# A two-block transformer on one core: the root of the new residual from three sums, and the residual normalised and transposed in quarters

**Trace summary.** The page is one execution under the profiler, slowest core; times in us unless marked ns, Lnnn a source line. Parts: engine busy times, 40 slices in busy tenths (PEclk is TensorE's granted clock), DMA queues, the critical chain, the costliest instruction groups (busy, mean ns, idle before and its releaser), DMA issues.

```text
span 3142.0 us, 43169 instructions
## 1 busy us (share of the span) xinstructions
PE 3007.2 (96%) x18049; PEld 2598.5 (83%) x18049; DVE 1831.4 (58%) x1758; ACT 1244.9 (40%) x1152; POOL 324.9 (10%) x463
## 2 busy tenths in 40 slices
PE   8899999996999999999698999998999999999998
PEld 3588777874999999888577888876888999999886
DVE  1476777787677775554545436664555555555444
ACT  0143545333444444344423333343344443434433
POOL 1000000001000000000103916640000000000000
PEclk9899999997999999999798999998999999999999
DMA  9777777894666655565435662224654555555564
GB/s 362 278 277 265 275 289 283 298 370 179 226 229 241 227 206 185 220 221 204 159 140 181 213 214 90 78 82 177 236 193 175 200 188 195 192 192 209 203 213 172
DMA packets 110393, 670.62 MB, mean 213 GB/s; under 512 B 23520, under 2 KB 25712, under 8 KB 33328
## 3 DMA queue, kind: packets, MB, share of 16 engines
q1 hardware_dynamic: 101584, 626.96, 55.2%
q0 software_dynamic: 8688, 41.93, 3.6%
HBM read 651.44 MB, written 17.40 MB: 213 GB/s over the span
## 4 chain that ended last, share of the span: by engine, by line
PE 90%; DVE 5%; DMA 2%; ACT 1%; issue 1%; SPq 0%; POOL 0%; DVEq 0%; POOLq 0%; ACTq 0%
PE acc L1852 27%; PE acc L1854 27%; PE acc L1853 27%; PE ms L1924 3%; PE tp L1899 1%; DVE w_lo L1154 1%; DMA w_raw<-w_stream 1%; DVE mod_sum L1229 1%; PE ms L2284 1%; PE acc L2313 0%; PE acc L2323 0%; DVE y L1195 0%; DMA w_raw<-ada_stream 0%; DMA ada<-ada_stream 0%; PE ms L2283 0%
## 5 line engine op out<-in xcount | busy, mean ns | idle before, releaser
L1154 DVE TENSOR_TENSOR w_lo<-w_raw,w_hi 128x2048 fp32r<-128x2048 f32 x484 | 1110.1, 2302 | 777.8 <-ACT w_hi L757 758.3
L757 ACT ACTIVATE w_hi<-w_raw 128x2048 fp32r<-128x2048 f32 x484 | 922.3, 1914 | 999.6 <-DMA w_raw<-w_stream 997.3
L1852 PE MATMUL acc<-h2T_hi,w_lo 128*128 128x256 f32 x2816 | 782.6, 278 | 1.6 <-DVE h2T_lo L1168 1.6
L1853 PE MATMUL acc<-h2T_lo,w_hi 128*128 128x256 f32 x2816 | 782.0, 278 | 0.0
L1854 PE MATMUL acc<-h2T_hi,w_hi 128*128 128x256 f32 x2816 | 781.9, 278 | 0.0
L1853 PEld LDWEIGHTS acc<-h2T_lo,w_hi 128*128 128x128 f32 x2816 | 530.8, 189 | 0.0
L1854 PEld LDWEIGHTS acc<-h2T_hi,w_hi 128*128 128x128 f32 x2816 | 530.3, 188 | 0.0
L1852 PEld LDWEIGHTS acc<-h2T_hi,w_lo 128*128 128x128 f32 x2816 | 528.5, 188 | 1.9 <-issue 1.8
L1852 PE MATMUL acc<-w_hi,hid_lo 128*128 128x512 f32 x704 | 274.7, 390 | 4.4 <-DVE w_lo L1154 4.4
L1853 PE MATMUL acc<-w_lo,hid_hi 128*128 128x512 f32 x704 | 274.5, 390 | 0.0
L1854 PE MATMUL acc<-w_hi,hid_hi 128*128 128x512 f32 x704 | 274.4, 390 | 0.0
(11 more groups left out here) (507 smaller groups left out, 3964.4 us busy)
## 6 DMA issues: line engine op xcount, KB each, us to landing
w_raw<-w_stream SPq DMA_DIRECT2D x484, 1024.0 KB, 4.8
ada<-ada_stream SPq DMA_DIRECT2D x64, 1024.0 KB, 6.9
w_raw<-ada_stream SPq DMA_DIRECT2D x32, 1024.0 KB, 5.8
g_dram<-gates_out SPq DMA_DIRECT2D x12, 512.0 KB, 7.1
gates_in<-g_dram POOLq DMA_DIRECT2D x12, 512.0 KB, 6.0
bias_rows<-b_in POOLq DMA_DIRECT2D x18, 256.0 KB, 6.2
x_res<-x POOLq DMA_DIRECT2D x2, 2048.0 KB, 13.3
g_dram<-gate_stage SPq DMA_DIRECT2D x8, 512.0 KB, 6.1
```

The source lines that it names most:

```text
L757: sc.activation(whi[:, s % 4], raw[:, s % 4], ACT.Copy).then_inc(hi_made, 1)
L1154: v.tensor_tensor(wlo[:, s % 4], raw[:, s % 4], whi[:, s % 4].bitcast(F32), ALU.subtract).then_inc(lo_made, 1)
L1852: mm(o, sl, mh, start=start, stop=False, skip_group_check=share)
L1853: mm(o, sh, ml, start=False, stop=False, skip_group_check=share)
```

**Old kernel.**

| what | before |
|---|---|
| median of three runs | 3143.05 us |
| the profiled execution, its span | 3143.77 us, 3142.0 us |
| PE busy | 3007.2 us (96%) |
| DVE busy | 1831.4 us (58%) |
| ACT busy | 1244.9 us (40%) |
| POOL busy | 324.9 us (10%) |
| low part of a weight slot, DVE L1154, one | 2302 ns, 484 of them |
| high part of a weight slot, ACT L757, one | 1914 ns, 484 of them |
| modulation product, DVE L1229, one of four for a group | 751 ns, 240 of them |
| PE's longest waits from 640 to 1720 us, both at a first transpose | 25.9 and 22.8 us |

**Computes.**

```python
def rms_norm(x, g):                      # x / sqrt(mean(x*x) + EPS) * g
...
        x = x + gt1 * rms_norm(y, g_post_mix[l])
        h = rms_norm(x, g_pre_ffn[l]) * (1.0 + sc2) + sh2
        y = conv_ffn(h, ...)
        x = x + gt2 * rms_norm(y, g_post_ffn[l])
...
    h = jnp.concatenate([meta, x], axis=1)
        n = rms_norm_2(h, norm_mix[l])
        z = n @ w_in[l]
        q_lat, kv_lat, k_r, u, gates = jnp.split(z, [OFF_Q, OFF_KV, OFF_KR, OFF_U], axis=-1)
```

**Modification.** At each of the two seams, with y the product's result, g its gain row and x the old residual, three sums for each row are kept for each chunk of 512 columns: x·(y g), (y g)·(y g) and x·x. With r1 the root over y, GpSimd forms the second root's mean square as xx + 2 r1 xy + r1² aa, without reading the new residual. The residual is written, scaled by r2, transposed and split in quarters. In the next stage's first chunk, group g waits for quarter g alone. The gain of the second norm (and the shift) is applied as columns after the transpose, so the row forms of `g_pre_ffn`, `mod[3]`, `mod[4]` and `norm_mix` are no longer fetched. The meta rows are normalised and transposed during the down product. The small product for the rotary key columns now comes behind the first chunk of the second block instead of ahead of it.

```diff
@@ gpsimd
+            def roots(so_far, sums, w, n):
...
+                add(r1, r1, q[:, :, 3])
+                root(r1, r1)
+                pool.wait_ge(sem("gained"), 8 * n)
+                add(xy, xy, sums[:, 0, :, 3])
+                add(xy, xy, xy)
+                pool.wait_ge(sem("sums"), 3 * n + 1)
+                add(aa, aa, sums[:, 1, :, 3])
+                mul(aa, aa, r1)
+                add(aa, aa, xy)
+                mul(aa, aa, r1)
+                add(aa, aa, xx_)
+                chain(g.tensor_scalar(aa, aa, 0.0, None, ALU.max))
+                root(r2, aa)
...
-            fetch("rows3", rowG2[:], bc(a["g_pre_ffn"]))
-            fetch("rows3", rowC2[:], bc(mod[3]))
...
-            fetch("rows3", rowS2[:], bc(mod[4]))
@@ scalar
-            chunk_squares(y1, 3, CH_OUT1 + 4)
-            tile_squares(junk2, "x1")
-            turns_hi(h2T[0], KD)
+            bank_squares(3, g0 + G_OUT1)
+            gain_squares(y1, sums1, 3, 4)
+            act.sem_inc(sem("sums"), 1)
+            split()
+            act.wait_ge(sem("mod_cols"), 3)
+            normed(y1, 0, 1, R_OUT1 + 1)
+            normed(y1, 1, 2, R_OUT1 + 1)
+            hi_mod(0)
+            normed(y1, 2, 3, R_OUT1 + 1)
+            hi_mod(1)
+            split()
+            normed(y1, 3, 4, R_OUT1 + 1)
+            hi_mod(2)
+            hi_mod(3)
@@ vector
+            def gained(y, n, row):
...
+                v.tensor_tensor(cols(y, n), b[:], row[:, n * C:(n + 1) * C].unsqueeze(1).to_broadcast([P, TT, C]),
+                                ALU.mult).then_inc(sem("gained"), 1)
...
+            def products(y, sums, n, count):
...
+                for t in range(TT):
+                    chain(v.scalar_tensor_tensor(prodj, cols(y, n)[:, t], 1.0, cols(x, n)[:, t], ALU.mult, ALU.mult,
+                                                 accum_out=sums[:, 0, t, n:n + 1]))
...
-                b = finish(0)
-                v.tensor_copy(cols(y1, n), b[:]).then_inc(acc_free, 1)
...
-            post(y1, rowA2, "x1")
...
-            turns_lo(h2T, KD)
+                dve.wait_ge(sem("ysq"), n + 1)
+                gained(y1, n, rowA2)
+                products(y1, sums1, n, n + 1)
+            rstd_wait()
+            norms.add()
+            x_new(y1, 0)
+            x_new(y1, 1)
+            split()
+            lo_mod(0)
+            x_new(y1, 2)
+            lo_mod(1)
+            split()
+            x_new(y1, 3)
+            lo_mod(2)
+            lo_mod(3)
@@ tensor
-            pe.wait_ge(sem("h2"), 1)
-            turns(y1, KD)
-            turned()
...
+            def quarters(y, count):
+
+                r = []
+
+                def ahead(g):
+                    for n in ((0, 1), (2,), (3,), ())[g]:
+                        pe.wait_ge(sem("x_normed"), count + n + 1)
+                        r.append(quarter(y, n))
+                    copied(r[g])
+                    copied(r[g] + 1)
+
+                return ahead
...
-            up_pairs(1)
+            cols_chunk(h2T, quarters(y1, 0))
+            cols_chunk(h2T)
...
+            rows_chunk(nT, TT, [4] * 4, META, ahead=quarters(y2, 4))
+            pe.wait_ge(sem("in2_lo"), 2)
             for k in range(KD):
                 ins = three(ms[1][0:ROPE, 0:L], krwh[:, k], krwl[:, k], nT[0][:, k], nT[1][:, k], k == 0, k == KD - 1)
             ins.then_inc(sem("kr"), 1)
```

More of the change, by code:

```diff
@@ L54 @@
 CH_DOWN1 = 18 + 12 + 4 + FC
-SSQ_LAT = 2 + 2 + 3 + 1
+SSQ_LAT = 4
 CH_DOWN2 = CH_DOWN1 + 4 + 4 + 8 + 4 + 8 + 4 + FC
 CH_OUT2 = CH_DOWN2 - FC - 4
-NORMS_META, NORMS_X3 = 6, 12
+R_OUT1, R_META, R_DOWN1, NORMS_X3 = 3, 5, 6, 10
 BRANCH = 6
@@ L216, in block_program @@
         rowA2, rowB2 = u("rowA2", [P, D], 0), u("rowB2", [P, D], 8)
-        rowS2, rowG2, rowC2 = u("rowS2", [P, D], 72), u("rowG2", [P, D], 80), u("rowC2", [P, D], 32)
+        scol2 = u("scale_cols2", [P, 2, KD], 72)
+        sums1 = u("sums1", [P, 3, TT, 4], 72.25)
+        work1 = u("root_tmp1", [P, 2, 2 * TT], 72.5)
+        modt2 = u("mod_tmp2", [P, 2, S], 74)
         h2T = [u("h2T_hi", [P, KD, S], -B64, F32R), u("h2T_lo", [P, KD, S], 16 - B64, F32R)]
@@ L304, in block_program @@
         sqj = brow[:, 0]
-        gcol = mcol[:, 0:KD]
+        gcol, gmix = mcol[:, 0:KD], mcol[:, KD:2 * KD]
+        prodj = brow[:, 1]
+        wflat = wconv[:].rearrange("p a b c -> p (a b c)")
+        metaT = wflat[:, 0:KD * META].rearrange("p (k s) -> p k s", s=META)
+        sums2 = wflat[:, 256:280].rearrange("p (i t c) -> p i t c", i=3, c=4)
+        work2 = wflat[:, 280:288].rearrange("p (i t) -> p i t", i=2)
         rrow = wconv[:].rearrange("p a b c -> p (a b c)")[:, 0:S]
         modr1 = wconv[0:2 * D // P].rearrange("p a b c -> p (a b c)")[:, 0:P]
-        modr2 = wconv[0:D // P].rearrange("p a b c -> p (a b c)")[:, P:2 * P]
         zc = brow[:].rearrange("p a b -> p (a b)").rearrange("p (f s) -> p f s", f=4)
@@ L546, in _, with root @@
             fetch("rows2", rowB2[:], bc(a["g_post_mix"]))
+            fetch("cols", scol2[:, 1], a["g_pre_ffn"])
+            def roots(so_far, sums, w, n):
+                q = ssq[:].rearrange("p (t c) -> p t c", c=4)
+                r1, r2 = rstd[:, 0:2], rstd[:, 2:4]
+                add, mul = (lambda o, a_, b_: chain(g.tensor_tensor(o, a_, b_, ALU.add))), (lambda o, a_, b_: chain(g.tensor_tensor(o, a_, b_, ALU.mult)))
+                def root(o, src):
+                    chain(g.tensor_scalar(o, src, 1.0 / D, EPS, ALU.mult, ALU.add))
+                    chain(g.tensor_tensor(o, o, mhalf[:, 0:2], ALU.pow))
+                    pool.sem_inc(sem("rstd"), 1)
+                xx_, xy, aa = w[:, 0, 0:2], w[:, 0, 2:4], w[:, 1, 0:2]
+                pool.wait_ge(sem("ysq"), so_far + 2)
+                add(r1, q[:, :, 0], q[:, :, 1])
+                pool.wait_ge(sem("ysq"), so_far + 3)
+                add(r1, r1, q[:, :, 2])
+                pool.wait_ge(sem("sums"), 3 * n)
+                pool.wait_ge(sem("gained"), 8 * n - 2)
+                for i, o in ((0, xy), (1, aa), (2, xx_)):
+                    add(o, sums[:, i, :, 0], sums[:, i, :, 1])
+                    add(o, o, sums[:, i, :, 2])
+                add(xx_, xx_, sums[:, 2, :, 3])
+                pool.wait_ge(sem("ysq"), so_far + 4)
+                add(r1, r1, q[:, :, 3])
[11 more added lines that the diff above has]
+                root(r2, aa)
@@ L554, in _ @@
[L554 to L558, removed]
             pool.wait_ge(pe_used, G_IN1 + G_MERGE + G_OUT1 + G_UP)
@@ L561, in _ @@
             fetch("rows4", rowB3[:], bc(a["g_post_ffn"]))
+            fetch("cols", gmix, a["norm_mix"])
             pool.wait_ge(sem("row4"), 1)
-            fetch("rows5", rowB3[:], bc(a["norm_mix"]))
-            pool.wait_ge(pe_used, G_IN1 + G_MERGE + G_OUT1 + G_UP + G_DOWN)
-            fetch("rows5", nmeta[:], a["meta"])
-            fetch("krw", krw[:], a["w_kr"])
[L568 to L572, removed]
+            fetch("rows4", nmeta[:], a["meta"])
+            pool.wait_ge(sem("ssq"), norms.n + 1)
+            norms.add()
+            mr = rstd[:META, 4:5]
+            chain(g.tensor_tensor(mr, rsum[:META, 0:1], rsum[:META, 1:2], ALU.add))
+            chain(g.tensor_tensor(mr, mr, rsum[:META, 2:3], ALU.add))
+            chain(g.tensor_tensor(mr, mr, rsum[:META, 3:4], ALU.add))
+            chain(g.tensor_scalar(mr, mr, 1.0 / D, EPS, ALU.mult, ALU.add))
+            chain(g.tensor_tensor(mr, mr, mhalf[:META, 0:1], ALU.pow))
+            pool.sem_inc(sem("rstd"), 1)
+            roots(4, sums2, work2, 2)
+            fetch("krw", krw[:], a["w_kr"])
+            fetch("krw", rope[:], a["rope"])
+            pool.wait_ge(sem("x_new"), 8)
             pool.dma_start(a["x_dram"], x[:]).then_inc(sem("x_saved"), 16)
-            pool.wait_ge(sem("nT"), 1)
+            pool.wait_ge(sem("in2_lo"), 1)
             fetch("kr", grow2[:, 0], bc(a["norm_q"]))
@@ L886, in chunk_squares, with square, bank_squares @@
                 act.sem_inc(sem("ysq"), 1)
-            def tile_squares(junk, name):
+            def square(src, dst):
+                chain(sc.activation(sqj[:], src, ACT.Square, accum_out=dst))
+            def bank_squares(n, ready):
+                act.wait_ge(pe_used, ready)
                 for t in range(TT):
-                    act.wait_ge(sem(name), t + 1)
-                    squares(lambda k: x[:, t], lambda k: junk[:], P, (t,), True)
-                    act.sem_inc(sem("ssq"), 1)
@@ L895, in _, with gain_squares @@
-            for n in range(3):
-                to(G_IN1 + G_MERGE + 4 * n + 6)
-                chunk_squares(y1, n, CH_OUT1 + n + 1)
-            to(G_IN1 + G_MERGE + G_OUT1 + 1)
-            chunk_squares(y1, 3, CH_OUT1 + 4)
-            tile_squares(junk2, "x1")
-            turns_hi(h2T[0], KD)
+                    square(bank(n)[:, t], ssq[:, t * 4 + n:t * 4 + n + 1])
+                act.sem_inc(sem("ysq"), 1)
+            def gain_squares(y, sums, n, ready):
```

(266 more changed lines are left out.)

25 lines of the change are left out of this document (10 added, 15 removed).

**Effect.** The edit hardly moved the run time (-0.39%).

Measured were 3130.79 us (median of 9 runs, 3127.43 to 3138.11) against 3143.37 us for the kernel before (median of 9, 3140.66 to 3151.51). The ratio is 0.9961, with a 95% interval of 0.9950 to 0.9972. That is 12.6 us less, where 35 us less had been forecast, and outside the forecast range.

A forecast was written before the change was run, and what follows sets the result against it. TensorE was taken to bound the kernel, idle at the seams while VectorE works through the residual. 3143 - 16 (first seam) - 20 (second seam) + 2 (losses) = 3109, likeliest 3108 us, range 3093 to 3122.

The forecast's parts named there:

- TensorE has slack enough for the sums in the down product: Down product: TensorE has enough slack to take the added sums; no cost was put there.
- A loss of 2 us: Out product: VectorE gets about 1.6 us of products per chunk and waits earlier for its gain row; 2 us lost in all.
- the row fetches which vanish relieve the DMA engines: Out product: the row fetches that vanish relieve a DMA share of 0.89; no separate time was given.
- 16 us were forecast: First seam: the first chunk ends some 43 us behind the seam, against 59, so 16 us gained.
- 15 us to the first group of matmuls: At the seam, what stays up to the first group: sums 5, second root 3, normalising a quarter 1, two quarters 6 us.
- 28 us for the chunk behind it: First chunk after the seam: four groups, some 22 us of matmuls at full clock, take about 28, held up by quarters.
- the root over the new residual: At the seam: the second root takes 3 us of the 15 us ahead of the first group.
- What follows the root up to the first group: At the seam: normalising one quarter takes 1 us, then turning and splitting two quarters 6 us.
- 20 us were forecast: Second seam: 69 us becomes 43 plus about 6 for the key product, so 20 us gained.
- The key product behind the first chunk: Second seam: the key product adds about 6 us to the 43 us.

**Why the prediction was wrong.**

**The main cause.** The change gained 31.2 us at the two seams and lost 16.5 us in the two products ahead of them, 12.6 of these in the first block's down product (258.2 us instead of 245.6). There the new sums tie the engines to one another. VectorE multiplies a finished chunk by its gain row and releases it only after ScalarE has squared it, and ScalarE had been given two weight splits (its rounding of a weight slot to the high part) to do first. The second of them needs a slot that is loaded only when the chunk is finished. VectorE stood still for 7.0 to 7.3 us at the end of each of the first three chunks, TensorE then waited 2.6, 1.4 and 2.7 us, and its granted clock dipped to a mean of 0.96 in the 40 us around the first and the last of these waits. With the squares merely moved ahead of those two splits, and nothing left out, the down product took 247.1 us and the kernel 3123.1 us (0.9932 of the kernel before, against 0.9961).

**The step that failed.** The prediction said that TensorE has slack enough for the sums in the down product, and put no cost there; it cost 12.6 us. As a statement on load it holds: VectorE is about half busy there, and with the order mended the same sums cost 1.5 us in the whole product (247.1 us instead of 245.6), 1.0 us of it TensorE's for the meta rows' transposes, which the change moved there. What it left out was the order: which instruction of ScalarE now stands between VectorE and its next weight slot, and what that instruction itself waits for.

**The out product.** A loss of 2 us was forecast for VectorE's load; it was 3.9 us. The mechanism named was not the one at work. ScalarE stopped for VectorE's product of chunk and gain row and so delayed the next high part, for which VectorE then waited 2 us in each of the first three chunks. With one weight split placed ahead of that stop the product took 98.4 us, less than the 101.3 us before the change. That the row fetches which vanish relieve the DMA engines agrees with the share there, 0.78 instead of 0.89, but no run separates it.

**The first seam.** 16 us were forecast and 11.2 came. The prediction put 15 us to the first group of matmuls and 28 us for the chunk behind it. The first came 19.7 us behind the product (756.9 to 776.6), and the chunk took 28.0 us from there, as forecast. The term that was mis-sized is the root over the new residual: 3 us were put for GpSimd's ten small operations, and they took 7.0 us. One add of 128x2 elements took 2.8 us across a weight split of VectorE, and three others 0.55 to 0.59 us, where an undisturbed one takes 0.20. With the split moved away the same add took 0.59 us and the root 4.7, still more than the 3 put for it. What follows the root up to the first group took 8.3 us where 7 had been put. The Trainium skill, "SBUF — State Buffer", section "SBUF: two separate sides", says that VectorE's instructions with two SBUF inputs and GpSimd's that read SBUF take a shared pair of ports by an exclusive lock for a whole instruction. By the ends this trace agrees: the add of 2.79 us, begun at 763.61, ends at 766.40, right behind the weight split that ran from 764.06 to 766.35. By the starts it does not show who held the ports, as the add is recorded as begun 0.45 us ahead of the split, while VectorE's last write of the residual was still running.

**The second seam.** 20 us were forecast and 20.0 came, in part by luck. The first group came 18.0 us behind the product (1535.4 to 1553.4) where 15 had been put, as the root took 7.3 us there as well, and the chunk took 25.6 us (to 1578.9) where 28 had been put; the two errors nearly cancel. The key product behind the first chunk ran at full clock, 6.2 us for its 48 matmuls (1578.8 to 1584.9), where it had taken 8.0 at a clock that rose only during it (1566.8 to 1574.8).

**What else moved.** The stretch ahead of the out product was 2.0 us longer in the profiled run of the changed kernel, and all that follows the seams 1.2 us. Neither was forecast, nor is a cause shown. With the same code ahead of the out product, the four kernels with a changed order reached it after 650.0 to 651.2 us, against 649.7 before and 651.7 here.

With three orders mended (the squares earlier in the down product, one split earlier in the out product, no split of VectorE during the root) and no work left out, the kernel took 3102.7 us, 0.9874 of the kernel before. Against the kernel after, the two products and the two seams were 23.0 us shorter in its profiled run. So what the forecast 35 us lacked was mostly lost to order, not absent. Another 9.3 us came from later, unedited code, where the granted clock no longer dipped, and not from the products or the seams.

**What to carry to other kernels.**

When sums are moved off a serial stretch into the product ahead of it, ask not only whether each engine has time for them. Ask what every engine does between its last weight slot and the sum, and whether that in turn waits for something which only the end of the chunk sets free. In this kernel moving one such sum two weight splits forward gave back 11 us. While a chain of tiny operations on GpSimd sets the time, VectorE should be given nothing long that reads two inputs from SBUF: one split of 2.3 us there made a 0.6 us add take 2.8.

**What the runs showed of the hardware.**

- The granted clock in the stage of the attention heads has two outcomes for the same instructions. Behind the kv latents it fell to 0.73 and 0.85 in two stretches of 20 us in the kernel after (0.77 and 0.89 in the kernel before) and stayed at 1.00 in the two kernels whose weight splits had been moved at the seams. Around the dip the same instructions took 36.0 us in the kernel after and 28.2 us in these two. TensorE was busy for the same 18.4 of 20 us in the first of the two stretches in either case, and its longest idle time in the 25 us before the clock fell was 1.4 us.
- At a granted clock of 1.00, and with TensorE busy throughout, the same 128x256 matmul took a mean of 276 ns from 840 to 880 us and 281 ns from 960 to 1000 us, in the kernels before and after alike. In the kernel after the first of these 40 us held 356 matmuls and the second 342. In the profiled run with the weight splits moved away from the root it took 281 ns from 800 us on, near the start of the up product, which was 4.4 us longer for it (477.0 us instead of 472.6). The column of the clock does not tell the two apart.
- Three GpSimd adds of 128x2 elements took 0.55 to 0.59 us each while VectorE wrote the residual in pieces of 0.75 us, and each ended 0.05 us behind such a piece. With VectorE idle the adds took 0.20 us.
